# A gMLP and conv-FFN layer on eight cores: scales inside x's first tile, halo rows turned by VectorE, a last half tile stored in one piece

## The chip, the cores and the metric

The kernel runs on the 8 cores of one Trainium2 chip. Every core does the same program on its own 256 of the 2048 tokens; nothing is exchanged. The metric is the time of the slowest core in microseconds. The names of the engines are those of the profile: PE is TensorE's matmul, PEld its weight load, DVE VectorE, ACT ScalarE, POOL GpSimd, SP SyncE, which here only issues DMAs. A "q" behind an engine (SPq) is its instruction queue.

## The reference

With DEPTH = 1 the layer is mixer A, a chunked causal gMLP gate, then a feed-forward layer with a causal convolution of three taps, then a final norm. D = 1024, A's width 2048 in 4 groups, FFN width 2816.

```python
def mixer_gmlp(h, w_in, b_in, v_norm_g, w_s, b_s, w_out):
    z = jax.nn.gelu(h @ w_in + b_in)
    u, v = jnp.split(z, 2, axis=-1)
    v = rms_norm(v, v_norm_g)                      # over 2048
    v = v.reshape(bsz, s // 128, 128, 4, 512)
    ws = jnp.where(mask, w_s, 0)                   # causal, 128x128 per group
    v = jnp.einsum('gts,bcsgd->bctgd', ws, v) + b_s.T[:, :, None]
    return (u * v.reshape(bsz, s, 2048)) @ w_out

def conv_ffn(h, w_up, conv_w, conv_b, w_down):
    z = causal_dwconv(h @ w_up, conv_w) + conv_b
    g, v = jnp.split(z, 2, axis=-1)
    return (jax.nn.silu(g) * v) @ w_down

x = x + mixer_gmlp(rms_norm(x, a_norm_g), ...)
x = x + conv_ffn(rms_norm(x, ffn_norm_g), ...)
return rms_norm(x, final_norm_g)
```

## The kernel before

**Tiling.** A core needs its 256 tokens and the two tokens before them (the halo) for the three taps, so it works on a width WIDE = 258 with features on the partitions. The gate works in chunks of 128 tokens, so for the halo the whole chunk before is needed: x is held as 8 tiles (KT) of 128 features x 384 tokens (CH = 3 chunks). Every matmul operand is split into a high and a low part in fp32r, and each product is three matmuls (high x high, high x low, low x high): `product`, line 817 for nearly all of them, and `v_first`, line 923, for the first panels.

**The stream of weights.** All weights come as 117 panels of 128 x 1024 fp32, 512 KB each, in the order V (16 panels, numbers from 0), U (16, from U0 = 16), the product out of the gate (O0), FFN up (Z0) and down (D0). SP loads them into four slots of w_raw. ACT writes the high part w_hi (line 323), DVE the low part w_lo (line 480), PE uses them. The loops `for p in range(PANELS)` on ACT and DVE carry all other work of these engines between the splits, at fixed values of p; an engine does its instructions in the order written. The first three panels are loaded in two halves (lines 288 and 291), with x's tile 0 (line 280) between the halves of panel 0, so that PE may start on half a panel.

**The start.** Each core's ACT queue loads the scales (the two norms' weights as 16 columns, 8 KB) into `par` (line 356) and ACT waits for them before it converts the first weight half (line 368). DVE waits for scales and x tile 0, multiplies x by its scale (line 608) and takes the low part (line 599). PE warms up with 17 matmuls on zeros (line 930), then needs `first_x_ready` (line 608) and `first_hi_ready` (line 368), and for the second half of panel 0 `w_hi_ready` (line 370).

**The halo of the gate.** After the product of U tile 3 (MIX_LAG - 1), `halo_sums` computes per group of 512 features a 4 x 512 block in PSUM, tokens on 4 partitions (rows 0 and 1 one partial sum, 2 and 3 the other). The four blocks are copied into rows 0, 32, 64 and 96 of `halo_rows`, groups 0 and 2 by ACT (line 419), after gelu of U tile 3, groups 1 and 3 by DVE (line 692), ahead of its split of panel U0 + 7. One iteration later, behind mix(0), PE transposes `halo_rows` in four 128 x 128 pieces (`halo_turn`, line 890) into PSUM, and DVE sums and scales the result (`halo_drain`, lines 545 to 551), just before it drains the first mix. `mix(i)` (lines 867 and 868) is the gate's product for feature tile i, in PSUM banks 1, 2, 3, 0 in turn, the banks that held the halo sums; so mix(0) waits for the copy of group 1, mix(1) for 2, mix(2) for 3, and mix(3) for DVE's first two steps on the turned rows. From tile 4 on each U iteration of PE is one `features_out` of 24 matmuls and one mix of an earlier tile.

**The tail.** The down product of the second column half ends with token tile 0, then token tile 1. For each, ACT squares it out of PSUM with a running sum (line 468), DVE makes the mean (line 752), POOL the inverse root (line 766), DVE multiplies PSUM by root and weights in one instruction (line 758, for tile 1 in two pieces of 256 columns), and SP stores it (lines 310 and 314). The other column half was multiplied by its weights earlier (line 745); ACT scales it by the root (line 472) and stores it from its own queue.

Of the kernel before, what the change touches and what calls it, by code (L numbers as in the profile page):

```python
# [15 lines left out]
P = 128  # L16
# [3 lines left out]
PANEL = 1024  # L20


def program(nc, x_t, weights, scales, params, gate_bias, gate_w, v_bias, out_gain, out):
# [47 lines left out]
    with ctx:  # L71
# [7 lines left out]
        w_raw = sb("w_raw", [P, RAW, PANEL])  # L79
# [3 lines left out]
        x = sb("x", [P, KT, CH * P])  # L83
        wide_x = x[:, :, OWN:CH * P]
# [39 lines left out]
        par = sb("par", [P, 2 * KT + params.shape[1]])  # L124
        g_mix, g_ffn = par[:, 0:KT], par[:, KT:2 * KT]
        b_u, g_v = par[:, 2 * KT:2 * KT + AT], par[:, 2 * KT + AT:2 * KT + 2 * AT]
        at = 2 * KT + 2 * AT
# [53 lines left out]
        gains_loaded = sem("gains_loaded")  # L181
# [48 lines left out]
        halo_taken = [sem(f"halo_taken{g}") for g in range(GROUPS)]  # L230
# [42 lines left out]

        X2_WINDOWS = (0, P, WIDE - P)
# [3 lines left out]
        def _(sp):  # L278
            def load_x(k):
                sp.dma_start(x[:, k, :], x_t[k]).then_inc(x_loaded[k], 16)  # L280


            for p in range(PANELS):
                if 0 < p < KT:
                    load_x(p)
                if p < HALVED:
                    halves = weights[p].rearrange("q n -> (q n)").rearrange("(h q n) -> h q n", h=2, q=P)
                    sp.dma_start(w_raw[:, p, 0:COLS], halves[0]).then_inc(first_loaded[p], 16)
                    if p == 0:
                        load_x(p)  # L290
# [12 lines left out]
                if p == 2 * RAW + 3:  # L303
                    sp.dma_start(par[:, 2 * KT:], params).then_inc(par_loaded, 16)
# [6 lines left out]
            for part in range(2):  # L311
                cols = slice(part * HALF_COLS, (part + 1) * HALF_COLS)
                sp.wait_ge(y_done, 2 + part)
                sp.dma_start(out[P:2 * P, COLS:D][:, cols], y[:, 1, 1, cols]).then_inc(y_stored, 16)
            sp.wait_ge(y_stored, 5 * 16)

        @block.scalar
        def _(act):
# [28 lines left out]
            def x_hi(k):  # L347
                act.wait_ge(x_loaded[k], 16)
                nc.scalar.activation(xg[:, 0, k, :], x[:, k, :], ACT.Copy, scale=g_mix[:, k:k + 1]).then_inc(xg_hi_ready, 1)

            def square_x(k):
                if k == 0:
                    act.wait_ge(x_loaded[0], 16)
                nc.scalar.activation(x_sq[:, k, :], x[:, k, :], ACT.Square).then_inc(x_squared, 1)

            act.dma_start(par[:, 0:2 * KT], scales).then_inc(gains_loaded, 16)
# [5 lines left out]
            act.wait_ge(gains_loaded, 16)  # L362
# [13 lines left out]
            for p in range(PANELS):  # L376
# [6 lines left out]
                if m is not None:  # L383
                    act.wait_ge(x2_done, m + 1)
                    nc.scalar.activation(operand_b[:, 0, m, :], wide_x[:, m, :], ACT.Copy,
# [731 lines left out]
```

## Time and profile before

| | before |
|---|---|
| median of 3 runs | 374.73 us (374.65, 374.73 and one disturbed one of 416.63) |
| the profiled execution | 374.66 us |
| its span, slowest core | 372.9 us; all cores 372.2 to 372.9 |
| busy: PE, DVE, ACT, POOL | 364.7, 268.1, 215.5, 42.7 us |
| matmuls | 2501 |
| DMA | 65.3 MB, mean 175 GB/s |

The execution lasts 1.8 us longer than its span, which goes from the first to the last instruction of a core. The page says "PE 98%", but its matmuls are pipelined and their ends are modelled: consecutive ones overlap, and a mean of 0.28 us for a matmul doesn't mean that one ends each 0.28 us. The order of time is better read in the chain of waits, whose pieces follow each other without overlap. A row of the timeline or the chain begins with its start and its length in us; "x24" means that 24 like instructions are merged; what stands in brackets is the idle time before and what ended it. A row of the windows view has the stretch, its length, then for PE, PEld, DVE, ACT and POOL the busy us with the count of instructions, PE's granted clock (1.00 is full), the share of time that the DMA engines were busy, and GB/s. "DMA to landing" is the time from an issue to its completion.

### The profile page before, as it was taken

How to read it: one execution, taken by the hardware profiler on the slowest of the kernel's cores; microseconds unless marked ns; L12 is line 12 of the kernel's file. 1: busy time of each engine (PE TensorE's matmuls, PEld its weight loads, DVE VectorE, ACT ScalarE, POOL GpSimd, SP SyncE). 2: the span in 40 equal slices, each digit the busy share in tenths (PEclk: the TensorE clock that was granted, in tenths of full speed). 3: DMA queues.
4: the chain of work that ended last, by engine and by line, in shares of the span. 5: the costliest groups of instructions: out<-in, count | busy, mean ns of one | idle time of the engine just before them, and what ended most of it. 6: DMA issues, size and time to landing. Idle time of an engine off the chain costs nothing.

```text
span 372.9 us, 6376 instructions; the slowest of 8 cores (372.2 to 372.9 us)
## 1 busy us (share of the span) xinstructions
PE 364.7 (98%) x2501; PEld 338.8 (91%) x2501; DVE 268.1 (72%) x419; ACT 215.5 (58%) x350; POOL 42.7 (11%) x68
## 2 busy tenths in 40 slices
PE   7999999999999999999999999999999999999993
PEld 6888888898999999999999999999999998888882
DVE  3695558689677787556699999998888887445422
ACT  3762795788544644554485678766665656334413
POOL 1002104210232340020422000000000000000001
PEclk9999999999999999999999999999999999999998
DMA  7999534356655417665554456665555555555303
GB/s 174 316 292 252 193 112 112 115 168 175 220 172 175 165 59 212 187 213 179 175 165 163 149 196 195 211 221 173 182 195 188 169 182 170 208 175 169 112 2 113
DMA packets 19614, 65.29 MB, mean 175 GB/s; under 512 B 2304, under 2 KB 3712, under 8 KB 19456
## 3 DMA queue, kind: packets, MB, share of 16 engines
q1 hardware_dynamic: 19152, 64.34, 55.5%
q8 instruction: 20, 0.33, 0.4%
q10 hardware_dynamic: 432, 0.53, 0.4%
q14 instruction: 10, 0.08, 0.1%
HBM read 63.82 MB, written 1.05 MB: 174 GB/s over the span
## 4 chain that ended last, share of the span: by engine, by line
PE 95%; DMA 2%; issue 1%; ACT 0%; SPq 0%; DVE 0%; POOLq 0%; POOL 0%; DVEq 0%
PE ps L817 89%; PE ps L923 3%; DMA w_raw<-weights 2%; PE ps L867 1%; PE ps L868 1%; PE ps L1026 0%; PE ps L841 0%; PE ps L882 0%; PE ps L880 0%; PE ps L848 0%; ACT w_hi L370 0%; POOLq L71 0%; POOL r_out L766 0%; DVE scratch L758 0%; PE ps L890 0%
## 5 line engine op out<-in xcount | busy, mean ns | idle before, releaser
L480 DVE TENSOR_TENSOR w_lo<-w_raw,w_hi 128x1024 fp32r<-128x1024 f32 x111 | 137.3, 1240 | 64.6 <-ACT w_hi L323 64.3
L323 ACT ACTIVATE w_hi<-w_raw 128x1024 fp32r<-128x1024 f32 x111 | 116.7, 1054 | 89.0 <-PE ps L817 81.8
L817 PE MATMUL ps<-operand_a,w_hi 128*128 128x258 f32 x768 | 138.4, 282 | 0.0
L817 PEld LDWEIGHTS ps<-operand_a,w_hi 128*128 128x128 f32 x768 | 119.0, 189 | 0.0
L817 PE MATMUL ps<-operand_a,w_lo 128*128 128x258 f32 x384 | 108.8, 283 | 0.0
L817 PE MATMUL ps<-operand_b,w_hi 128*128 128x258 f32 x448 | 82.0, 284 | 0.0
L817 PEld LDWEIGHTS ps<-operand_a,w_lo 128*128 128x128 f32 x384 | 72.5, 189 | 0.0
L817 PEld LDWEIGHTS ps<-operand_b,w_hi 128*128 128x128 f32 x448 | 69.3, 189 | 0.3
L817 PE MATMUL ps<-operand_b,w_lo 128*128 128x258 f32 x224 | 63.1, 282 | 0.0
L817 PE MATMUL ps<-w_hi,operand_c 128*128 128x512 f32 x176 | 55.6, 395 | 0.0
L817 PE MATMUL ps<-w_hi,operand_a 128*128 128x512 f32 x156 | 49.2, 394 | 0.0
L817 PEld LDWEIGHTS ps<-operand_b,w_lo 128*128 128x128 f32 x224 | 42.2, 189 | 0.0
L817 PEld LDWEIGHTS ps<-w_hi,operand_c 128*128 128x128 f32 x176 | 33.2, 188 | 7.6
L817 PEld LDWEIGHTS ps<-w_hi,operand_a 128*128 128x128 f32 x156 | 29.6, 190 | 6.4
L817 PE MATMUL ps<-w_lo,operand_c 128*128 128x512 f32 x88 | 34.7, 394 | 0.0
L583 DVE SCALAR_TENSOR_TENSOR scratch<-ps,par,scratch 128x256 f32<-128x256 f32 x64 | 30.8, 481 | 1.1
L817 PE MATMUL ps<-w_lo,operand_a 128*128 128x512 f32 x78 | 30.9, 396 | 0.0
L772 POOL TENSOR_TENSOR normed<-x,r_wide 128x258 f32<-128x258 f32 x16 | 15.3, 961 | 47.4 <-DVE operand_b L519 25.9
L817 PEld LDWEIGHTS ps<-w_lo,operand_c 128*128 128x128 f32 x88 | 16.6, 188 | 3.8
L766 POOL TENSOR_TENSOR r_out<-mean_out,minus_half 128x1 f32<-128x1 f32 x2 | 1.1, 550 | 162.3 <-DVE mean_out L752 162.3
L817 PEld LDWEIGHTS ps<-w_lo,operand_a 128*128 128x128 f32 x78 | 14.7, 188 | 3.3
L441 ACT ACTIVATE scratch<-ps,par 128x256 f32<-128x256 f32 x32 | 17.5, 547 | 0.0
(104 smaller groups left out, 317.5 us busy)
## 6 DMA issues: line engine op xcount, KB each, us to landing
w_raw<-weights SPq DMA_DIRECT2D x111, 512.0 KB, 3.8
w_raw<-weights SPq DMA_DIRECT2D x6, 256.0 KB, 7.1
x<-x_t SPq DMA_DIRECT2D x8, 192.0 KB, 7.6
row<-v_bias SPq DMA_DIRECT2D x1, 1024.0 KB, 9.5
b_s<-gate_bias SPq DMA_DIRECT2D x1, 516.0 KB, 12.7
row<-out_gain SPq DMA_DIRECT2D x1, 512.0 KB, 6.1
out<-scratch ACTq DMA_DIRECT2D x2, 256.0 KB, 2.8
ws<-gate_w SPq DMA_DIRECT2D x1, 256.0 KB, 9.9
```

Of the source, the lines that this page charges most:

```text
L323: nc.scalar.activation(w_hi[:, p % SPLIT, :], w_raw[:, p % RAW, :], ACT.Copy).then_inc(w_hi_ready, 1)
L441: nc.scalar.activation(conv[:, i % 2, h, :], src, ACT.Identity, scale=conv_w[:, HALO, j:j + 1], bias=conv_b[:, j:j + 1]).then_inc(conv_beg ...
L480: nc.vector.tensor_tensor(w_lo[:, p % SPLIT, :], w_raw[:, p % RAW, :], w_hi[:, p % SPLIT, :].bitcast(f32), ALU.subtract).then_inc(w_ready, 1)
L583: nc.vector.scalar_tensor_tensor(out=into, in0=src[:, tap:tap + TOKENS], scalar=conv_w[:, tap, j:j + 1], in1=into, op0=ALU.mult, op1=ALU.a ...
L766: nc.gpsimd.tensor_tensor(dst, src, minus_half[:, 0:src.shape[-1]], ALU.pow).then_inc(root_ready, 1)
L772: nc.gpsimd.tensor_tensor(normed[:, nth % 2, :], wide_x[:, nth % KT, :], r_wide[:, which, :], ALU.mult).then_inc(normed_ready, 1)
L817: mm = nc.tensor.matmul(out_ap, left[l], right[r], start=first and n == 0, stop=last and n == 2)
L867: nc.tensor.matmul(ps[:, mix_bank(i), at:at + 2 * P], v_hi, ws_own[:, c - 1, g], start=True, stop=False)
L868: mm = nc.tensor.matmul(ps[:, mix_bank(i), at:at + P], v_lo, ws_own[:, c - 1, g, 0, :], start=False, stop=True)
L923: mm = nc.tensor.matmul(ps[:, v_bank(f, c), :], x_parts[c][l], w_parts[r], start=k == 0 and n == 0, stop=False)
```

## The change

Three edits in one.

*Start.* x, the scales and w_raw now lie in one tile `front`: x tiles in reverse order, so that tile 0 is the last, then the 16 columns of scales, then w_raw, which so begins 12352 bytes into the tile (3088 columns). A new input `first` has x's tile 0 with the scales at the end of each row, 400 columns, and is loaded by one DMA on SP's queue in the place of tile 0. ACT's own DMA and the semaphore `gains_loaded` are gone. ACT's first conversion waits for its weight half alone.

*Halo.* The copies no longer go by group: ACT copies groups 0 and 1 (`side` 0), DVE groups 2 and 3, each in four instructions of 4 rows x 256 elements (8 runs of 32, out of two PSUM banks), so that `halo_rows` holds 32-column blocks which a block-wise 32 x 32 transpose turns into the right place. Both stand one iteration earlier: at p = U0 + 2, ahead of the split of panel U0 + 6, where ACT waits for two halo sums and DVE for all four. DVE transposes the 128 x 512 rows into `squares` at the head of `halo_drain`. `halo_turn` is gone from PE. mix(0) waits for all eight copies, mix(1) to mix(3) for nothing of the halo.

*Tail.* For each token tile DVE multiplies PSUM by the weights right after the mean, while POOL computes the root, and then scales the result by the root in SBUF, in one instruction over 512 columns. The second tile is stored by one DMA of 256 KB.

```diff
-        w_raw = sb("w_raw", [P, RAW, PANEL])
+        front = sb("front", [P, KT * CH * P + 2 * KT + RAW * PANEL])
+        x = [front[:, (KT - 1 - k) * CH * P:(KT - k) * CH * P] for k in range(KT)]
+        at = KT * CH * P
+        g_mix, g_ffn = front[:, at:at + KT], front[:, at + KT:at + 2 * KT]
+        w_raw = front[:, at + 2 * KT:].rearrange("p (s n) -> p s n", s=RAW)
+        first_home = front[:, (KT - 1) * CH * P:at + 2 * KT]
...
+        def halo_block(side, q):
+            half = halo_rows[q * BLOCK:q * BLOCK + 2 * HALO, side * (COLS // 2):(side + 1) * (COLS // 2)]
+            return half.rearrange("r (i j) -> r i j", j=BLOCK)
+
+        def halo_features(side, q):
+            banks = ps[0:2 * HALO, side * (GROUPS // 2):(side + 1) * (GROUPS // 2), :]
+            return banks.rearrange("r b (t q j) -> r (b t) q j", q=P // BLOCK, j=BLOCK)[:, :, q, :]
...
                     if p == 0:
-                        load_x(p)
+                        sp.dma_start(first_home, first).then_inc(x_loaded[p], 16)
...
-            for part in range(2):
-                cols = slice(part * HALF_COLS, (part + 1) * HALF_COLS)
-                sp.wait_ge(y_done, 2 + part)
-                sp.dma_start(out[P:2 * P, COLS:D][:, cols], y[:, 1, 1, cols]).then_inc(y_stored, 16)
-            sp.wait_ge(y_stored, 5 * 16)
+            sp.wait_ge(y_done, 2)
+            sp.dma_start(out[P:2 * P, COLS:D], y[:, 1, 1, :]).then_inc(y_stored, 16)
+            sp.wait_ge(y_stored, 4 * 16)
...
-            act.dma_start(par[:, 0:2 * KT], scales).then_inc(gains_loaded, 16)
...
-            act.wait_ge(gains_loaded, 16)
...
+                if p == U0 + MIX_LAG - 2:
+                    act.wait_ge(rows_cleared, 1)
+                    act.wait_ge(halo_summed, GROUPS // 2)
+                    for q in range(P // BLOCK):
+                        nc.scalar.activation(halo_block(0, q), halo_features(0, q), ACT.Copy).then_inc(halo_taken[0], 1)
                 if p + SPLIT < PANELS:
                     split(p + SPLIT)
...
-                    if i == MIX_LAG - 1:
-                        act.wait_ge(rows_cleared, 1)
-                        for g in range(0, GROUPS, 2):
-                            act.wait_ge(halo_summed, g + 1)
-                            nc.scalar.activation(halo_rows[g * BLOCK:g * BLOCK + 2 * HALO, :],
-                                                 ps[0:2 * HALO, MIX_BANKS[g], :], ACT.Copy).then_inc(halo_taken[g], 1)
...
-                turned = ps[:, MIX_BANKS[0], :].rearrange("p (t g r) -> p g t r", t=per, g=GROUPS)
+                turned = squares[:, :].rearrange("p (g t r) -> p g t r", g=GROUPS, t=per)
...
+                for side in range(2):
+                    dve.wait_ge(halo_taken[side], P // BLOCK)
+                nc.vector.transpose(squares[:, :], halo_rows[:, :]).then_inc(halo_turned, 1)
...
-                if p == U0 + MIX_LAG - 1:
+                if p == U0 + MIX_LAG - 2:
                     dve.wait_ge(rows_cleared, 1)
-                    for g in range(1, GROUPS, 2):
-                        dve.wait_ge(halo_summed, g + 1)
-                        nc.vector.tensor_copy(halo_rows[g * BLOCK:g * BLOCK + 2 * HALO, :],
-                                              ps[0:2 * HALO, MIX_BANKS[g], :]).then_inc(halo_taken[g], 1)
+                    dve.wait_ge(halo_summed, GROUPS)
+                    for q in range(P // BLOCK):
+                        nc.vector.tensor_copy(halo_block(1, q), halo_features(1, q)).then_inc(halo_taken[1], 1)
...
+                nc.vector.tensor_tensor(y[:, c, 1, :], ps[:, D_BANKS[1][c], :], g_out[:, COLS:D],
+                                        ALU.mult).then_inc(y_gained, 1)
+                dve.wait_ge(y_gained, 3 + c)
                 dve.wait_ge(root_ready, 4 + c)
-                for part in range(1 + c):
-                    cols = slice(part * HALF_COLS, (part + 1) * HALF_COLS) if c else slice(0, COLS)
-                    nc.vector.scalar_tensor_tensor(out=y[:, c, 1, cols], in0=ps[:, D_BANKS[1][c], cols],
-                                                   scalar=r_out[:, c:c + 1], in1=g_out[:, COLS:D][:, cols],
-                                                   op0=ALU.mult, op1=ALU.mult).then_inc(y_done, 1)
+                nc.vector.tensor_scalar(y[:, c, 1, :], y[:, c, 1, :], r_out[:, c:c + 1], None,
+                                        ALU.mult).then_inc(y_done, 1)
...
-                if i < len(MIX_BANKS) - 1:
-                    pe.wait_ge(halo_taken[i + 1], 1)
-                elif i == len(MIX_BANKS) - 1:
-                    pe.wait_ge(halo_step, 2)
-                else:
+                if i == 0:
+                    for side in range(2):
+                        pe.wait_ge(halo_taken[side], P // BLOCK)
+                if i >= len(MIX_BANKS):
                     pe.wait_ge(mix_drained, i - len(MIX_BANKS) + 1)
...
-            def halo_turn():
...
-                if i == MIX_LAG:
-                    halo_turn()
```

## Rows read from the trace of the kernel before

**Rows 1.** the windows view, core 0; columns in the section on the profile

```profile
8.40:19.10 10.70, 10.67 (x46) 8.73 (x47) 6.97 (x11) 8.69 (x16) 0.00 (x0) 1.00 0.99 311
366.80:372.90 6.10, 0.00 (x0) 0.00 (x0) 1.03 (x3) 1.40 (x3) 0.55 (x1) 0.85 0.48 172
```

**Rows 2.** the page, part 4: shares of the chain of waits

```profile
PE 95%; DMA 2%; issue 1%; ACT 0%; SPq 0%; DVE 0%; POOLq 0%; POOL 0%; DVEq 0%
```

**Rows 3.** the chain of waits, start, core 0 (start us, us, what)

```profile
1.72 5.92 DMA w_raw<-weights
...
8.43 10.68 PE ps L923 x45
19.11 12.49 PE ps L817 x54
```

**Rows 4.** the timeline of the tail, core 0 (start us, us, then what)

```profile
367.51 0.16 DVE L752 SCALAR_TENSOR_TENSOR mean_out<-ss_out,ss_out_half 128x1 f32<-128x1 f32 x1 [1.20 <-ACT squares L468]
367.75 0.55 POOL L766 TENSOR_TENSOR r_out<-mean_out,minus_half 128x1 f32<-128x1 f32 x1 [2.23 <-DVE mean_out L752]
368.34 0.88 DVE L758 SCALAR_TENSOR_TENSOR scratch<-ps,r_out,row 128x256 f32<-128x256 f32 x2 [0.67 <-POOL r_out L766]
...
368.86 0.82 SPq L314 DMA_DIRECT2D out<-scratch  x2
369.09 0.34 ACTq L474 DMA_DIRECT2D out<-scratch  x1
```

**Rows 5.** the timeline of the start, core 0

```profile
4.00 0.63 ACT L368 ACTIVATE w_hi<-w_raw 128x512 fp32r<-128x512 f32 x1 [1.25 <-DMA par<-scales]
...
4.31 0.42 DVE L608 TENSOR_SCALAR operand_a<-x,par 128x384 fp32r<-128x384 f32 x1 [2.96 <-DMA x<-x_t]
```

**Rows 6.** the chain of waits, start, core 4

```profile
18.36 12.49 PE ps L817 x54
```

**Rows 7.** the chain of waits around the halo sums, core 0

```profile
86.59 0.23 PE ps L880
...
87.52 2.87 PE ps L817 x24
...
90.79 0.45 PE ps L890 x4
91.25 2.88 PE ps L817 x24
...
94.53 2.93 PE ps L817 x24
```

**Rows 8.** the timeline around the halo copies, ACT and DVE, core 0

```profile
88.94 1.18 ACT L419 ACTIVATE halo_rows<-ps 4x512 f32<-4x512 f32 x2
90.48 1.06 ACT L323 ACTIVATE w_hi<-w_raw 128x1024 fp32r<-128x1024 f32 x1 [0.36 <-PE ps L817]
...
95.31 1.24 DVE L480 TENSOR_TENSOR w_lo<-w_raw,w_hi 128x1024 fp32r<-128x1024 f32 x1 [0.82 <-ACT w_hi L323]
```

**Rows 9.** instruction groups of DVE by form (busy us, mean ns | idle before)

```profile
L692 DVE COPY halo_rows<-ps 4x512 f32<-4x512 f32 x2 | 1.4, 682 | 0.1
L745 DVE TENSOR_TENSOR scratch<-ps,row 128x512 f32<-128x512 f32 x2 | 1.3, 684 | 0.0
...
L608 DVE TENSOR_SCALAR operand_a<-x,par 128x384 fp32r<-128x384 f32 x1 | 0.4, 420 | 3.0 <-DMA x<-x_t 3.0
...
L643 DVE COPY r_wide<-ps 128x256 f32<-128x256 f32 x1 | 0.4, 417 | 0.0
```

**Rows 10.** line L314, the last half tile's two stores, core 0

```profile
DMA to landing us min/median/max: 1.9/2.6/3.3
```

**Rows 11.** DMA issues by line, 256 KB stores (size, us to landing)

```profile
out<-scratch ACTq DMA_DIRECT2D x2, 256.0 KB, 2.8
out<-scratch SPq DMA_DIRECT2D x1, 256.0 KB, 3.1
```

**Rows 12.** the timeline of DVE, low half of weight panel 3

```profile
16.36 1.23 DVE L480 TENSOR_TENSOR w_lo<-w_raw,w_hi 128x1024 fp32r<-128x1024 f32 x1 [1.19 <-ACT w_hi L323]
```

More of the change, by code:

```diff
@@ L20, with program @@
 PANEL = 1024
-def program(nc, x_t, weights, scales, params, gate_bias, gate_w, v_bias, out_gain, out):
+def program(nc, x_t, weights, first, params, gate_bias, gate_w, v_bias, out_gain, out):
     f32 = mybir.dt.float32
@@ L76, in sem @@
             return ctx.enter_context(nc.semaphore(name))
-        w_raw = sb("w_raw", [P, RAW, PANEL])
+        front = sb("front", [P, KT * CH * P + 2 * KT + RAW * PANEL])
[4 more added lines that the diff above has]
+        first_home = front[:, (KT - 1) * CH * P:at + 2 * KT]
         w_hi = sb("w_hi", [P, SPLIT, PANEL], f32r)
         w_lo = sb("w_lo", [P, SPLIT, PANEL], f32r)
-        x = sb("x", [P, KT, CH * P])
-        wide_x = x[:, :, OWN:CH * P]
+        wide_x = [tile[:, OWN:CH * P] for tile in x]
         operand_a = sb("operand_a", [P, 2, AT * WIDE], f32r)
@@ L229, in program @@
         halo_summed = sem("halo_summed")
-        halo_taken = [sem(f"halo_taken{g}") for g in range(GROUPS)]
+        halo_taken = [sem(f"halo_taken{side}") for side in range(2)]
         halo_turned = sem("halo_turned")
@@ L348, in x_hi @@
                 act.wait_ge(x_loaded[k], 16)
-                nc.scalar.activation(xg[:, 0, k, :], x[:, k, :], ACT.Copy, scale=g_mix[:, k:k + 1]).then_inc(xg_hi_ready, 1)
+                nc.scalar.activation(xg[:, 0, k, :], x[k], ACT.Copy, scale=g_mix[:, k:k + 1]).then_inc(xg_hi_ready, 1)
             def square_x(k):
                 if k == 0:
-                    act.wait_ge(x_loaded[0], 16)
-                nc.scalar.activation(x_sq[:, k, :], x[:, k, :], ACT.Square).then_inc(x_squared, 1)
-            act.dma_start(par[:, 0:2 * KT], scales).then_inc(gains_loaded, 16)
+                    act.wait_ge(first_loaded[0], 16)
+                nc.scalar.activation(x_sq[:, k, :], x[k], ACT.Square).then_inc(x_squared, 1)
             act.wait_ge(constants, 2)
@@ L598, in x_lo @@
                     dve.wait_ge(first_x_ready, 1)
-                nc.vector.scalar_tensor_tensor(out=xg[:, 1, k, :], in0=x[:, k, :], scalar=g_mix[:, k:k + 1],
+                nc.vector.scalar_tensor_tensor(out=xg[:, 1, k, :], in0=x[k], scalar=g_mix[:, k:k + 1],
                                                in1=xg[:, 0, k, :].bitcast(f32), op0=ALU.mult,
@@ L771, in normed_tiles @@
                         pool.wait_ge(h_ready, nth - 1)
-                    nc.gpsimd.tensor_tensor(normed[:, nth % 2, :], wide_x[:, nth % KT, :], r_wide[:, which, :],
+                    nc.gpsimd.tensor_tensor(normed[:, nth % 2, :], wide_x[nth % KT], r_wide[:, which, :],
                                             ALU.mult).then_inc(normed_ready, 1)
@@ L883, in halo_sums @@
                                      start=False, stop=True).then_inc(halo_summed, 1)
-            def halo_turn():
-                for g in range(GROUPS):
-                    pe.wait_ge(halo_taken[g], 1)
-                for t in range(COLS // P):
-                    mm = nc.tensor.matmul(ps[:, MIX_BANKS[0], t * P:(t + 1) * P], halo_rows[:, t * P:(t + 1) * P],
-                                          ident[:, :], start=True, stop=True, is_transpose=True)
-                mm.then_inc(halo_turned, 1)
             def v_step(p, f, k, t):
@@ L1026, in _ @@
                         nc.tensor.matmul(ps[:, D_BANKS[half][c], m * P:(m + 1) * P],
[L1027 removed]
+                                         x[half * (COLS // P) + m][:, (c + 1) * P:(c + 2) * P], ident[:, :],
                                          start=m == 0, stop=False, is_transpose=True)
@@ L1104 @@
             "x_t": np.ascontiguousarray(rows.T.reshape(kt, P, tokens + P)),
-            "weights": weights, "scales": scales,
+            "weights": weights,
+            "first": np.ascontiguousarray(np.concatenate(
+                [rows[:, :P].T, scales], axis=1)),
             "params": np.ascontiguousarray(np.concatenate(small + [past], axis=1)),
```

24 lines of the change are left out of this document (10 added, 14 removed).

## The prediction

> **What bounds the kernel now.** I read the cores view first, for whether this execution is disturbed: no core stands apart (the table above has their spans), so a gain has to come on all eight, since the slowest counts. Then the windows: from 8.4 to 19.1 us PE is busy for 10.67 of 10.70 us at a granted clock of 1.00, the higher level, 2.4 GHz, and after 366.8 it does nothing [rows 1]. The page's chain of waits puts 95% of the span on PE [rows 2]. TensorE is thus the bound: an instruction taken out of its stream counts in full, while ACT, DVE and DMA count only where PE waits for them. The chain in order of time says where PE is not running [rows 3]. There are two places. Up to 8.43 us it waits for data. After its last matmul comes a tail of about 6 us of square, mean, root, scaling and store [rows 4]. So the change can act in three places: the start, PE's stream in the middle, the tail.
>
> **Start: scales in x's first tile.** Removed: ACT's issue of the scales, their 8 KB on its queue, and ACT's and DVE's wait for them. Added: 64 bytes on each of the 128 rows of the first x load, on SP's queue, so these 8 KB now stand ahead of the second weight half there; at the 311 GB/s of [rows 1] that is 0.03 us. ACT starts its first conversion at 4.00, when the scales land; it may now start when the first weight half is there. But who waits for that? PE's first matmul needs this conversion (ends 4.63) and also DVE's L608, which waits for x until 4.31 and ends at 4.73 [rows 5]. x is the later one. And PE's first group is not what sets the rest: PE stops again until the second weight half has landed, 7.64, and ACT has converted it; it goes on at 8.43 [rows 3]. The removed wait hides behind x, and x behind the second half. I take 0. Bounds: on core 4, where the landings fall well, the first L817 matmul starts at 18.36 instead of 19.11 [rows 3, 6]. So 0.75 is what a start can be worth on one core; for the slowest of eight I allow 0.4 gained, and 0.2 lost.
>
> **Middle: the transposes leave TensorE.** Removed from PE: the four transposes of L890, 0.45 us of its chain from 90.79. The L817 group behind them takes 2.88 instead of the 2.93 of a group behind a mix, so 0.05 comes back [rows 7]. Checked another way: the two rounds from 87.52 to 94.53 take 7.01; the new ones would be 2.87 + 0.40 and 2.93 + 0.40, that is 6.60 (0.40 is a mix: 2.87 after 87.52 is 90.39, and the next piece starts at 90.79). Gain: 0.41 us, as long as PE doesn't wait.
>
> Does it? mix(0) starts at 90.39 and now waits for all eight copies. ACT's four stand ahead of its split(U0 + 6) and wait for the second halo sum, done at 86.59 [rows 7]. One 4x512 copy takes ACT 0.59, four of half the length between 4 x 0.29 and 4 x 0.59, so they end between 87.8 and 89.0 [rows 8]. DVE waits for the fourth sum, 87.52 [rows 7]. A 4x512 copy takes it 0.68 and a 128x256 one from PSUM 0.42 [rows 9]. I take 0.42, the row of the same length: 87.5 + 1.7 = 89.2, and 90.3 with 0.68. Both lie before 90.39. The cover is 1.2 us by my value, 0.1 by the bound.
>
> Queued behind ACT's early wait are the split of panel U0 + 6, the gelus of U tiles 2 and 3 and the split of U0 + 7; behind DVE's, the low halves of those panels. ACT does two copies' worth of work either way, but gains up to 1.2 us of it (four at 0.59), has 0.36 idle before 90.48 [rows 8], and so is up to about 1 us late there. PE needs panel U0 + 6 and gelu 2 first at 94.1, by the new count; at worst they are ready at 89.0 + 1.06 + 1.24 = 91.3. DVE in addition gets the 32x32-block transpose of 128x512, which no row shows. Bounds: a 512-element operation, 0.68, and the 1024-element subtraction, 1.24 [rows 8, 9]; I take 0.7. It delays the four halo_drain steps and mix_drain(0). The 0.82 that DVE idles before 95.31 takes most of that up [rows 8], and the drain's next reader on PE is mix(4), some 9 us later. Nothing reaches PE.
>
> **Tail: one store, the weights beside the root.** Now, for the second token tile: mean 367.51 to 367.67, root 367.75 to 368.30, DVE's two products 368.34 to 369.22, SP's two stores 368.86 to 369.68 and so the later one issued near 369.27, ACT's at 369.09 [rows 4]. The SP pair takes 1.9 and 3.3 us to land [rows 10]: the later one is done at 369.27 + 3.3 = 372.6, which is what the span of 372.9 ends with. New: the product with the weights, L745's kind, 0.68 [rows 9], starts right behind the mean, 367.7, and ends at 368.35, as the root arrives. The root covers it; without that cover it would cost 0.68. Then a scaling of 128x512 from SBUF; L608, the same operation on 128x384, takes 0.42, so 0.42 x 4/3 = 0.56 at most if all of it grows with the length, and 0.5 as I take it [rows 9]; 0.68 is the far bound, that of a two-input product. It ends at 368.87, and SP issues 256 KB at 368.9. The first tile's store of that size, issued beside ACT's, took 3.1 us, ACT's 2.8 [rows 11]. So 368.9 + 3.1 = 372.0 and 369.09 + 2.8 = 371.9, or 372.2 if ACT's is now the one served last. Gain 0.4 to 0.6 by these; I take 0.35, since the 512 KB that both stores move are the same. Bounds: 0, if those bytes alone set the end, and 0.6.
>
> **Sum.** 0 + 0.41 + 0.35 = 0.76 us. The profiled execution took 374.66 with its span of 372.9; 374.66 - 0.76 = 373.9. The median of the runs, 374.73, is 0.07 higher, which I leave out. About 2% (7.5 us) is what a measurement of this kernel can tell from no change, so my forecast counts as the same.
>
> **Rivals.** (A, slower) The loads at the start get slower. w_raw now begins 12352 bytes into the common tile, 64 past a multiple of 256, for every panel. DMA is busy 0.99 of 8.4 to 19.1 [rows 1], so a lower rate shows at once in landings. DVE finishes panel 3 at 17.59, having taken up its wait for ACT's half of it [rows 12]; PE turns to it when its L923 pieces are done, 19.11 [rows 3], and I count 1.1 us of cover, not 1.5, since the chain's pieces begin late by a matmul. That stands against some 15.9 us since the load of 1.72. It decides from 7% slower loads; at 13% PE is 0.95 late and the time is 374.85; at 20% it is 376.0. For it: only the offset. Against it: the rows stay 4 KB. The Trainium skill, "DMA: Bandwidth & Descriptors", on how a descriptor splits into transactions, says that one which doesn't start at a multiple of 256 bytes also pays for the bytes below its start. By that rule a 4 KB row would pay for 64 more, an estimated 1.6%, 0.25 us late at panel 3 and so inside the cover; no row here has such an offset. Chance 0.08.
>
> (B) The tail gives nothing: 374.66 - 0.41 = 374.25. For it: both versions end with 512 KB from two queues. Against it: a landing comes 2.8 to 3.1 after its issue even for a store that has them half to itself, so latency counts more than bytes. Chance 0.2. (C) The copies become mix(0)'s wait. DVE's would need over 0.72 each; at 0.82 the 0.41 is used up: 374.3. Speaks for it: the 0.68 row lies close. Chance 0.06. (D) The start follows the earlier ACT and the freed queue, 0.4: 373.5. Chance 0.11. The forecast as summed, within 0.3: 0.55.
>
> The range runs from 373.2 (D with the best tail gives 373.25) to 374.85 (A at 13%; B with a start 0.2 worse gives 374.45). Faster by over 2%: 0.01, PE having no 7.5 us of idle time to give back. Slower by over 2%: 0.01, a stall that no row hints at. Same: 0.98.
>
> **What would show it.** PE's chain without L890 and a plain round of 3.33 in its place; no PE idle before mix(0); DVE's last halo copy ending 1.7 after its first starts; the transpose near 0.7. At the end the product covered by the root, the scaling near 0.5, one SP store issued 2.1 us after PE's end, where the later of two was issued 2.5 after it, landing 3.1 later. At the start the first L817 matmul near 19.1 on the slowest cores. I am wrong if PE waits anywhere after 8.5 us, if the scaling takes 0.68 or more, or if the last store still lands 5.8 us after PE's end.

## The result, and the profile after

| | before | after |
|---|---|---|
| median | 374.73 us (12 runs) | 373.99 us (12 runs) |
| ratio, 95% interval | | 0.9979 [0.9969, 0.9988] |
| profiled execution, span of its slowest core | 374.66, 372.9 us | 373.84, 372.1 us |
| spans of its cores, mean | 372.2 to 372.9, 372.60 | 370.8 to 372.1, 371.61 |
| matmuls | 2501 | 2497 |

The ratio is -0.79 us, the medians differ by 0.74, the profiled executions by 0.82: faster by two tenths of a per cent, and by the bound of 2% the same. 373.9 was forecast. In some executions the cores of one or both dies run at a granted clock near 0.92, some 4% slower, or lower still; ratios leave those out, and where a whole group of runs was like that I compare the spans of the undisturbed cores alone.

The mean core lost 0.99 us. To place it I cut each core's stream at four events of the profile and took means over the cores:

| stretch, us | before | after |
|---|---|---|
| start to the first halo sum | 85.51 | 85.28 |
| halo sums to the first transposes ahead of the down product (303.7 in before) | 218.13 | 217.69 |
| from there to the last square | 63.12 | 63.18 |
| last square to the end of the span | 5.84 | 5.46 |

So 0.23 at the start, 0.44 in the middle, 0.38 in the tail, and 0.06 given back between the middle and the tail. The middle, in the chain of waits of core 3, the slowest:

```profile
87.36 2.87 PE ps L822 x24
90.23 0.12 PE ps L871
90.35 0.06 PE ps L872
90.41 0.17 PE ps L871
90.58 0.06 PE ps L872
90.64 2.93 PE ps L822 x24
...
93.97 2.93 PE ps L822 x24
```

From 87.36 to 93.97 two rounds take 6.61 us, where [rows 7] has 7.01 from 87.52 to 94.53. The four transposes are gone, and mix(0), lines 871 and 872, starts the moment the product ends. The timeline shows why: first ACT, then DVE.

```profile
86.53 1.57 ACT L409 ACTIVATE halo_rows<-ps 4x256 f32<-4x256 f32 x4 [0.85 <-PE ps L886]
88.13 1.06 ACT L331 ACTIVATE w_hi<-front 128x1024 fp32r<-128x1024 f32 x1
...
93.67 1.06 ACT L331 ACTIVATE w_hi<-front 128x1024 fp32r<-128x1024 f32 x1 [1.49 <-PE ps L822]
```

```profile
87.47 1.75 DVE L698 COPY halo_rows<-ps 4x256 f32<-4x256 f32 x4 [0.80 <-PE ps L886]
89.25 3.82 DVE L484 TENSOR_TENSOR w_lo<-front,w_hi 128x1024 fp32r<-128x1024 f32 x3
92.99 0.70 DVE L550 STREAM_TRANSPOSE squares<-halo_rows 128x512 f32<-128x512 f32 x1
```

ACT's copies end at 88.10, DVE's at 89.22, and mix(0) starts at 90.23: 1.0 us of cover. The transpose takes 0.70, and ACT is idle again, 1.49 us of it, before 93.67. Now the tail, by the timeline of core 3, and the landings of SP's store (line 322) and of ACT's two (line 478):

```profile
366.11 0.40 PE L822 MATMUL ps<-w_hi,operand_c 128*128 128x512 f32 x1
366.55 0.60 ACT L472 ACTIVATE squares<-ps 128x512 f32<-128x512 f32 x1 [0.54 <-PE ps L822]
...
367.27 0.16 DVE L757 SCALAR_TENSOR_TENSOR mean_out<-ss_out,ss_out_half 128x1 f32<-128x1 f32 x1 [1.42 <-ACT squares L472]
367.35 0.68 DVE L760 TENSOR_TENSOR scratch<-ps,row 128x512 f32<-128x512 f32 x1
367.51 0.55 POOL L771 TENSOR_TENSOR r_out<-mean_out,minus_half 128x1 f32<-128x1 f32 x1 [2.26 <-DVE mean_out L757]
368.10 0.72 ACT L476 ACTIVATE scratch<-scratch,r_out 128x512 f32<-128x512 f32 x1 [0.86 <-POOL r_out L771]
368.17 0.48 DVE L764 TENSOR_SCALAR scratch<-scratch,r_out 128x512 f32<-128x512 f32 x1
368.68 0.34 SPq L322 DMA_DIRECT2D out<-scratch  x1
368.85 0.34 ACTq L478 DMA_DIRECT2D out<-scratch  x1
```

```profile
DMA to landing us min/median/max: 2.5/2.5/2.5
...
DMA to landing us min/median/max: 2.8/2.8/2.9
```

The product with the weights ends at 368.03, inside the root's 368.06. SP's store is issued 2.17 us after PE's last matmul and lands 2.5 later, at 371.2. ACT's is issued 0.17 behind it, takes 2.8 to 2.9, and ends the span. In before it was the second store of SP that did [rows 4, 10].

The start, core 3:

```profile
3.98 0.63 ACT L373 ACTIVATE w_hi<-front 128x512 fp32r<-128x512 f32 x1 [1.67 <-DMA front<-weights]
...
4.59 0.42 DVE L614 TENSOR_SCALAR operand_a<-front 128x384 fp32r<-128x384 f32 x1 [3.23 <-DMA front<-first]
...
6.41 0.63 ACT L375 ACTIVATE w_hi<-front 128x512 fp32r<-128x512 f32 x1 [1.81 <-DMA front<-weights]
```

ACT waits for its weights instead of the scales, and x is again the later one, at 4.59 (4.31 in [rows 5]). What no step of the prediction named stands further on. Page part 4, then the chain of core 3, then the waits of PE on core 6 from 8.5 us on (us in total, times, the longest):

```profile
PE 88%; DMA 5%; DVE 1%; issue 1%; ACT 1%; SPq 1%; POOLq 0%; POOL 0%
```

```profile
22.18 10.17 DMA front<-weights
...
32.37 1.07 ACT w_hi L331
...
35.32 0.67 DVE operand_c L497 x3
...
36.02 0.51 PE ps L853 x2
36.53 23.57 PE ps L822 x102
```

```profile
PE ps L853 <- DVE operand_c L497: 1.0, 1, 1.0
```

At 36 us PE needs the norm's roots spread over a diagonal (line 853). DVE makes that diagonal behind its split of a panel, which ACT could convert only once it had landed, at 32.35. So PE waits: 0.28 us on core 3, 0.7 on core 4, 1.0 on core 6. On no core of the profile before does it, but the cover there is small: on core 0 the diagonal is ready 0.38 us before PE comes to it.

### The profile page after: what moved, and what is told of

Same layout as the page of the kernel before. It is cut to its first block, busy times and chain, and to the rows that moved or that the text cites. A ratio compares the mean times of both kernels' runs of the same rounds, so it can differ in the third digit from the quotient of the medians.

```text
span 372.1 us, 6373 instructions; the slowest of 8 cores (370.8 to 372.1 us)
## 1 busy us (share of the span) xinstructions
PE 365.0 (98%) x2497; PEld 338.7 (91%) x2497; DVE 269.6 (72%) x423; ACT 216.0 (58%) x352; POOL 43.4 (12%) x68
## 3 DMA queue, kind: packets, MB, share of 16 engines
HBM read 63.82 MB, written 1.05 MB: 174 GB/s over the span
## 4 chain that ended last, share of the span: by engine, by line
PE 88%; DMA 5%; DVE 1%; issue 1%; ACT 1%; SPq 1%; POOLq 0%; POOL 0%
PE ps L822 85%; DMA front<-weights 5%; PE ps L871 1%; ACT w_hi L331 1%; DVE w_lo L484 1%; PE ps L872 1%; PE ps L1019 0%; SPq L290 0%; SPq L301 0%; SPq L298 0%; PE ps L853 0%; PE ps L886 0%; PE ps L884 0%; ACT scratch L362 0%; DVE scratch L598 0%
## 5 line engine op out<-in xcount | busy, mean ns | idle before, releaser
L484 DVE TENSOR_TENSOR w_lo<-front,w_hi 128x1024 fp32r<-128x1024 f32 x111 | 137.7, 1243 | 62.0 <-ACT w_hi L331 61.3
L331 ACT ACTIVATE w_hi<-front 128x1024 fp32r<-128x1024 f32 x111 | 116.7, 1054 | 87.6 <-PE ps L822 82.8
L777 POOL TENSOR_TENSOR normed<-front,r_wide 128x258 f32<-128x258 f32 x16 | 15.9, 1000 | 47.8 <-DVE operand_b L523 25.9
```

The costliest lines, as they stand in the source:

```text
L331: nc.scalar.activation(w_hi[:, p % SPLIT, :], w_raw[:, p % RAW, :], ACT.Copy).then_inc(w_hi_ready, 1)
L484: nc.vector.tensor_tensor(w_lo[:, p % SPLIT, :], w_raw[:, p % RAW, :], w_hi[:, p % SPLIT, :].bitcast(f32), ALU.subtract).then_inc(w_ready, 1)
L777: nc.gpsimd.tensor_tensor(normed[:, nth % 2, :], wide_x[nth % KT], r_wide[:, which, :], ALU.mult).then_inc(normed_ready, 1)
```

## The experiments

Two theories beside the forecast, which says that each part acts by its own term (0, 0.41, 0.35): that the gain is the middle alone, with start and tail hidden, and that the common tile costs time by its offset. The first group takes the parts one at a time.

**The halo alone** (before, with the edit of the halo and nothing else):

```diff
+                nc.vector.transpose(squares[:, :], halo_rows[:, :]).then_inc(halo_turned, 1)
-                if i == MIX_LAG:
-                    halo_turn()
```

> The halo edit alone, on the kernel before. My theory: TensorE loses four transposes, 0.41 us off the round in its chain (3.73 to 3.28 and then 3.33, net 0.41), nothing else moves; time 374.7 - 0.4 = 374.3, a ratio of 0.9989. Rival 'given back': the pace of the last 120 matmuls, which took 28.0 us in all eight cores of the changed kernel and 27.9 in all eight of the one before, goes with the shorter instruction stream of TensorE; then 28.0 shows here too and the gain is 0.3.

**The tail alone**:

```diff
+                nc.vector.tensor_tensor(y[:, c, 1, :], ps[:, D_BANKS[1][c], :], g_out[:, COLS:D],
+                                        ALU.mult).then_inc(y_gained, 1)
+            sp.dma_start(out[P:2 * P, COLS:D], y[:, 1, 1, :]).then_inc(y_stored, 16)
```

> The tail edit alone, on the kernel before. My theory: the last store is issued 0.4 us earlier against TensorE's end (2.1 instead of 2.5 after it) and the span ends 0.4 earlier: 374.3, ratio 0.9989. Rival 'bytes set the end': the same 512 KB leave from two queues, nothing is gained, ratio 1.000. The last 120 matmuls take 27.9 us if their slower pace belongs to the halo edit.

**The start alone**:

```diff
-            act.wait_ge(gains_loaded, 16)
+                        sp.dma_start(first_home, first).then_inc(x_loaded[p], 16)
```

> The start edit alone (common tile, scales at the end of the first x rows), on the kernel before. My theory: ACT may start earlier but x and the second weight half still set TensorE's start; ratio 1.000 within 0.1%, the halo sums start at 85.5 on average over the cores as before. Rival 'the start follows': the cores' halo sums start 0.2 to 0.4 earlier on average, as the changed kernel's mean of 85.28 against 85.51 hints, ratio 0.9992. Rival 'offset slows the loads': ratio above 1.001 and weight panels 3 and 4 landing later than 15.3 and 18.0.

**The whole change, with w_raw moved to a multiple of 256 bytes**:

```diff
-        w_raw = front[:, at + 2 * KT:].rearrange("p (s n) -> p s n", s=RAW)
+        w_raw = front[:, at + 2 * KT + 48:].rearrange("p (s n) -> p s n", s=RAW)
```

> The changed kernel with 48 unused columns between the scales and w_raw, so that each weight row starts at a multiple of 256 bytes again. My theory: no difference to the changed kernel (ratio to the kernel before 0.998, the DMA rate from 8.4 to 19.1 us the same within 2%). Rival 'the offset costs': the rate rises by 1.6% or more and the time falls by 0.1 to 0.3 us below that of the changed kernel.

Measured, as the mean span of the undisturbed cores of all executions on that chip, with its standard error (18 to 30 cores each; nearly every execution had disturbed ones, so there is no ratio for this group):

| kernel | mean span, us | against before |
|---|---|---|
| before | 372.26 ± 0.08 | |
| halo alone | 371.68 ± 0.07 | -0.58 ± 0.11 |
| tail alone | 372.05 ± 0.05 | -0.21 ± 0.10 |
| start alone | 372.30 ± 0.07 | +0.04 ± 0.11 |
| all, aligned | 371.61 ± 0.08 | -0.65 ± 0.11 |

The halo carries most of it, and its stretch (halo sums to down) says the same with less noise: 217.64 against 218.13, that is 0.49, where tail alone and start alone have 218.13. Core 1 of the halo kernel:

```profile
86.56 2.87 PE ps L826 x24
...
89.83 2.93 PE ps L826 x24
...
93.17 1.86 PE ps L826 x15
```

The two rounds take 6.61 again. The start alone, which has the offset, is worth nothing that can be seen, and so the offset costs nothing that can be seen. The tail's sign is right and its size is uncertain. The aligned kernel is at -0.65; the whole change with the offset did not run on this chip, and on another (below) it is at -0.57, the same within the error.

The rival "given back" of the halo's expectation looked at the last 120 matmuls. They take 28.04 to 28.06 us on every core of the kernel before and of the halo alone, so it isn't the halo that slows them. On three of eight cores of the changed kernel, and on three of the start alone, they take 28.17. In all profiles together 28.17 shows on 20 of 56 cores with the common tile at its offset, on none of 48 cores without the tile, and on none of the 8 of the aligned kernel. What slows them is open; it is 0.12 us on such a core.

**The tail's two halves**, each in before: one store behind the old single instruction, and the weights beside the root with the old two stores.

```diff
-            for part in range(2):
+            sp.wait_ge(y_done, 2)
+            sp.dma_start(out[P:2 * P, COLS:D], y[:, 1, 1, :]).then_inc(y_stored, 16)
```

> On the kernel before, only the store in one piece: the product with root and weights runs over 512 columns in one instruction, 0.75 us, after the root, and one store of 256 KB follows. Theory 'latency from the last issue': the issue comes at 368.34 + 0.75 = 369.1, 0.15 before the later of the two stores of before, so 0.1 to 0.2 is gained. Rival 'the second store in the queue is what lands late': the whole 0.4 of the tail is gained, ratio 0.9989. Rival 'bytes': nothing.

```diff
+                nc.vector.tensor_tensor(y[:, c, 1, :], ps[:, D_BANKS[1][c], :], g_out[:, COLS:D],
+                                        ALU.mult).then_inc(y_gained, 1)
+                    nc.vector.tensor_scalar(y[:, c, 1, cols], y[:, c, 1, cols], r_out[:, c:c + 1], None,
+                                            ALU.mult).then_inc(y_done, 1)
```

> On the kernel before, only the weights applied beside the root: the scaling by the root in two pieces of 256 columns, 0.35 us each, and the two stores as before. Theory 'latency from the last issue': the pieces end at 368.7 and 369.0, SP issues at 368.7 and 369.1 (an issue takes 0.4), the later store is issued 0.15 earlier than before and 0.1 to 0.2 is gained. Rival 'the first piece counts': nothing changes, ratio 1.000.

Ratios 0.9999 [0.9986, 1.0013] and 0.9996 [0.9986, 1.0006]: in the whole time neither shows. From the last square to the end they take 5.60 and 5.73 us, against 5.84 of before and 5.46 of the whole change: about 0.2 and 0.1. The timeline of the one-store kernel, core 0, shows what is left:

```profile
368.30 0.75 DVE L755 SCALAR_TENSOR_TENSOR scratch<-ps,r_out,row 128x512 f32<-128x512 f32 x1 [0.67 <-POOL r_out L763]
369.05 0.36 ACTq L472 DMA_DIRECT2D out<-scratch  x1
369.08 0.34 SPq L312 DMA_DIRECT2D out<-scratch  x1
```

One product of 512 columns takes 0.75 where the two of 256 took 0.88, so the single store goes out 0.13 ahead of the later of the two. With both edits of the tail the scaling takes 0.48 instead, and the order of the queues turns round: SP issues first, and ACT's store ends the kernel.

**Is the cover before mix(0) real?** In the changed kernel DVE does its four copies twice, the first time into `squares`, where nothing reads them:

```diff
+                        nc.vector.tensor_copy(squares[q * BLOCK:q * BLOCK + 2 * HALO, 0:COLS // 2]
+                                              .rearrange("r (i j) -> r i j", j=BLOCK), halo_features(1, q))
+                    for q in range(P // BLOCK):
```

> The changed kernel with DVE's four halo copies made a second time, to a dummy place, ahead of the real ones. Theory 'cover of 1.0 us': DVE's copies end at 87.47 + 8 x 0.44 = 91.0, mix(0) would start at 90.23, so TensorE waits for 0.8 us before it, and the time rises by 0.8 over the changed kernel's, to 374.8. Rival 'no cover needed': no wait shows and the time stays at 374.0.

Ratio to before 1.0011 [1.0001, 1.0021]; the mean core is at +0.44 us, where the changed kernel is below before. The gain of the halo is more than used up. DVE, then the chain, core 4:

```profile
88.74 1.70 DVE L698 COPY squares<-ps 4x256 f32<-4x256 f32 x4 [1.63 <-PE ps L889]
90.45 1.75 DVE L701 COPY halo_rows<-ps 4x256 f32<-4x256 f32 x4
```

```profile
88.64 2.87 PE ps L825 x24
91.51 0.80 issue
92.31 0.36 PE ps L874
```

The copies end at 92.20, 0.69 behind the product's end, and PE stands still for 0.80; then the first piece of the mix takes 0.36 instead of 0.12. All eight cores show this 0.8. So 1.70 us more on DVE cost 1.05 here (the two rounds take 7.66) and 1.13 in the stretch of the mean core, more than the 0.69 by which the copies are late: a wait of PE has a price of its own, about 0.35 beside the lateness. The rival in which the copies become mix(0)'s wait is thus a real mechanism. It only starts 1.0 us further out than where the kernel stands.

**Copies where they stood before**, one iteration later, all else as changed:

```diff
-                if p == U0 + MIX_LAG - 2:
+                if p == U0 + MIX_LAG - 1:
```

> The changed kernel with the copies where they were before, one iteration later on ACT (after the gelu of U tile 3) and on DVE (behind the split of panel U0 + 6). Theory: ACT's copies then run from 88.9 to 90.4 and DVE's from 88.6 to 90.4, mix(0) waits for 0.1 to 0.3 us, and so most of the 0.41 is kept: time 374.2. Rival 'sooner was needed': the wait is over 0.4 and eats the gain, 374.5 or more. Rival 'nothing': no wait, 374.0.

Ratio 0.9983 [0.9973, 0.9993], mean core -0.57. The changed kernel itself did not run on this chip, so these say only that a gain is left. The chain of core 6, and PE's wait as core 0 lists it:

```profile
89.83 0.38 ACT halo_rows L424
...
90.26 0.39 PE ps L871
...
94.29 1.75 PE ps L822 x14
```

```profile
PE ps L871 <- ACT halo_rows L424: 0.2, 1, 0.2
```

On core 6 the product's last matmul ends at 90.17 and ACT's last copy at 90.21. The profile lists a wait on two cores only, of 0.2, but the two rounds show more (from the first matmul of one product to that of the next but one). They take 6.61 on every core of the changed kernel; here they take 6.61 on three cores, 6.85 on one, and 7.00 to 7.08 on four (7.00 on core 6), as much as the 7.01 of before. On core 6 the first piece of the mix takes 0.39 instead of 0.12, behind a copy that is only 0.04 late. In the middle stretch the mean core loses 0.31 against the changed kernel (218.00 against 217.69). So "sooner" is part of the gain: the turn on DVE gives 0.40 where the copies are early, and half of the cores lose all of it where they are not.

**The changed kernel again, and each of the other parts taken out of it**, on a third chip (the edits are the hunks of the change, reversed):

```diff
+            act.dma_start(par[:, 0:2 * KT], scales).then_inc(gains_loaded, 16)
+            act.wait_ge(gains_loaded, 16)
```

> The changed kernel itself, as the reference of this group on one chip. Expected: ratio to the kernel before 0.9975 to 0.998, the mean over undisturbed cores 0.9 to 1.0 us below that of the kernel before, as in its first measurement (spans 371.6 against 372.6).

> The changed kernel without the start edit (halo and tail edits stay). My recorded theory: the start is worth 0, so time and span equal those of the changed kernel within 0.1. Rival 'the start follows the landings': over 30 undisturbed cores without and 28 with the start edit, the first line-L817 weight load of TensorE came at 18.48 and 18.20, x landed 0.24 earlier and the second half 0.25 earlier, so this kernel is 0.25 to 0.3 us slower than the changed one.

```diff
+            for part in range(2):
+                cols = slice(part * HALF_COLS, (part + 1) * HALF_COLS)
+                sp.wait_ge(y_done, 2 + part)
```

> The changed kernel without the tail edit. My theory: the stretch from the last square to the span's end is 5.8 us instead of 5.5, so 0.3 to 0.35 slower than the changed kernel. Rival 'the offset of the tiles shortened the tail': the start edit alone had 5.6 there, so only 0.15 is lost.

| kernel | ratio, 95% interval | mean span of undisturbed cores, us |
|---|---|---|
| before | 1 | 372.43 ± 0.04 |
| all of the change | 0.9992 [0.9966, 1.0018] | 371.86 ± 0.06 |
| without the start | 1.0002 [0.9987, 1.0017] | 371.76 ± 0.06 |
| without the tail | 0.9983 [0.9968, 0.9999] | 371.95 ± 0.05 |

The time of the slowest core is too coarse here. By the mean core the change is worth 0.57 on this chip, the start -0.10 ± 0.08 (without it the core is if anything shorter), the tail 0.09 ± 0.08. For the whole change 0.9 to 1.0 had been expected, from a single execution of each kernel. The surprise is the tail: taking its edit out should have given back 0.35. The stretch from the last square to the end is 5.49 us in that kernel, as short as the 5.51 of the whole change. Its core 3:

```profile
369.61 0.88 DVE L765 SCALAR_TENSOR_TENSOR scratch<-ps,r_out,row 128x256 f32<-128x256 f32 x2 [0.67 <-POOL r_out L773]
370.12 0.82 SPq L324 DMA_DIRECT2D out<-scratch  x2
370.37 0.34 ACTq L480 DMA_DIRECT2D out<-scratch  x1
```

Instructions and issues stand exactly as in [rows 4]; only the landing differs. The later SP store takes 2.5 to 2.9 us on its eight cores, against 2.8 to 3.3 in before. The kernel with the start alone has that too (2.5 to 2.7, stretch 5.47), and the kernel without the start, which keeps the tail's edit, has 5.47 as well. So the common tile (or the lack of ACT's early load) shortens the last landing by some 0.3, and the edit of the tail shortens the same stretch by another way; each gives the 0.35 alone, and together they give 0.38, not 0.7. In the whole time the start alone doesn't show that gain (+0.04 ± 0.11 above), and why it doesn't is open. Which of the things that the start edit moves does it (the place of the tiles in SBUF, that of the inputs in memory, ACT's queue) was not taken apart and stays open.

**Why is an earlier start worth so little?** The profiles at hand answer a part of that. Over their undisturbed cores (the aligned kernel's profile has none, the second queue's is left out) I read when the first matmul behind the v_first pieces starts (line 817 or 822), and when the norm's spread does (line 853 of after):

| mean, us | first matmul behind v_first | norm's spread | cores where PE waits for the spread |
|---|---|---|---|
| scales apart (38 cores) | 18.65 | 36.08 | 4 |
| scales in x's tile (44 cores) | 18.55 | 36.04 | 9 |

These are 0.10 ± 0.10 and 0.04 ± 0.10 apart. Two cores of the kernel without the tail weigh on this: they come to the first event at 20.2 and 20.6, because their first matmuls follow each other about every 0.45 us until 9.7 and 10.6, and every 0.23 after that; their clock record has the full level only from there. Without these two the lower row is 18.46 and 35.97, that is 0.19 and 0.12 ahead of the upper one, with errors of 0.08.

The stretch between the two events takes 17.3 us when PE runs through. It doesn't where the diagonal is late: of the 25 cores that began before 18.4 us ten waited, of the 57 later ones three. What decides is the weight panel ahead of the diagonal. On the 13 cores that waited ACT began on it, as it landed, 13.7 to 15.0 us after the first event; on the others 12.7 to 13.9 us after. An early core has less cover for a late landing, but many have enough. The profile of the kernel without the start edit, core 0, has the same wait:

```profile
PE ps L855 <- DVE operand_c L498: 1.1, 1, 1.1
```

It comes from an early core and a late landing, not from the change. In the profiled execution of after, the mean core reached the first of these events 0.61 us ahead of before (18.18 against 18.79) and the second only 0.27 ahead (35.84 against 36.11), and 0.23 is what the table above still has at 85 us. The repeats on the third chip have none of it (first halo sum within 0.03 of each other with and without the start edit): that 0.23 is scatter of the start.

**A second queue at the start**, to see whether the loads there can be hurried: ACT's queue, now free, takes the second half of panel 0.

```diff
+            act.dma_start(w_raw[:, 0, COLS:PANEL], halves[1]).then_inc(w_loaded[0], 16)
```

> The changed kernel with the second half of weight panel 0 loaded from ACT's queue at the very start instead of third on SP's. Theory 'a second queue disturbs the first': it shares the DMA engines from the first byte, x and the first half land up to 0.5 later, TensorE's first matmul is later, and the time is 0 to 0.3 above the changed kernel's. Rival 'the second half is the bound': it lands 1 us earlier, the stop of TensorE between the halves goes, and the time falls by 0.2 to 0.4 below it.

Ratio 1.008 [1.0061, 1.01]. The timeline of core 3, its slowest:

```profile
5.26 0.63 ACT L377 ACTIVATE w_hi<-front 128x512 fp32r<-128x512 f32 x1 [2.52 <-DMA front<-weights]
6.05 0.63 ACT L379 ACTIVATE w_hi<-front 128x512 fp32r<-128x512 f32 x1 [0.16 <-DMA front<-weights]
...
7.60 0.42 DVE L618 TENSOR_SCALAR operand_a<-front 128x384 fp32r<-128x384 f32 x1 [6.25 <-DMA front<-first]
```

The second half comes sooner (6.05; 6.41 in after), but x comes at 7.60 instead of 4.59, and PE's first piece follows at 8.07. Over the cores x is 2.1 us late, the first matmul behind the v_first pieces 2.5 on average and up to 4.9 (23.4), and the kernel about 3, where 0 to 0.3 was expected.

The lateness of x is only a part of it. The cores fall into two groups: where x landed by 6.3 us, that first matmul starts at 18.8 to 19.4; where it landed at 6.9 or later, at 21.6 to 23.4. On these four cores PE runs a part of its first pieces at half the pace. The windows view of core 4, where PE had stood idle from 5.1 to 7.4 us, shows the clock beside the count of matmuls:

```profile
8.20:11.50 3.30, 3.30 (x9) 2.62 (x9) 2.72 (x5) 2.46 (x5) 0.00 (x0) 0.50 1.00 304
11.60:15.00 3.40, 3.40 (x16) 2.77 (x15) 2.44 (x5) 2.29 (x6) 0.00 (x0) 1.00 1.01 329
```

The granted clock was at its lower level, 1.2 GHz, in the first stretch and at 2.4 GHz in the second. On the other three cores the record has the full level only from 13.3 to 14.0 us on. This delay is no longer inside any cover.

## Why the prediction was right, and where not

*Time.* 373.9 forecast, 373.99 measured, within 373.2 to 374.85. On the third chip the mean core gained 0.57, so 0.76 is at the upper edge of what repeats. That the slowest core came out within 0.1 is in part luck: the cores of this one execution lie 1.3 us apart.

*Middle, 0.41.* Right in size and mechanism: 6.61 for the two rounds, as worked out, 0.44 to 0.49 in the stretch and 0.58 ± 0.11 in the whole when done alone. DVE's copies took 1.75 together where 1.7 was taken, ended at 89.22 (forecast 89.2), and the cover was 1.0 (forecast 1.2; PE comes to mix(0) 0.16 earlier on this core, DVE's end doesn't move). ACT's took 0.39 each, within the bounds of 0.29 and 0.59, and closer to the half. The transpose took 0.70, as taken. The lateness was absorbed where it was said to be, in the idle time ahead of the next splits. That the copies stand an iteration earlier is needed for it: in their old place five of eight cores lose 0.24 to 0.47 of the gain.

*Tail, 0.35.* In the profile the stretch shrank by 0.38, and the steps up to the issue came as forecast: product covered, scaling 0.48 for 0.5, issue 2.17 behind PE's end for 2.1. The landing was mis-sized: 3.1 was taken for SP's store, from the first tile's [rows 11], and it is 2.0 to 2.6 over the cores. With 3.1 SP's would end the span; in fact ACT's does, 2.5 to 3.0 behind an issue that no edit touched. That case was in the text only as an alternative (372.2). And the 0.35 is not a term that can be added freely: beside the start edit the tail edit is worth 0.09 ± 0.08, as its removal showed. Rival B, a tail worth nothing, described that second measurement better than the forecast did.

The scaling of 128x512 at 0.48 against 0.42 for 128x384 (L764 and L614 above) is 0.06 for 128 more columns, about 0.5 ns each. The Trainium skill, "VectorE: DVE Perf Modes", "Mode 2×_2P — use both read ports for one tensor", says that a `tensor_scalar` in SBUF may read through both ports and so reach twice the rate in fp32 too, and that `tensor_tensor` may not; the trace agrees: the `tensor_tensor` of DVE's split, all in SBUF, takes 0.69 for 512 columns (L621 of after) and 1.23 for 1024 (L484), so 1.05 ns for each of the 512 more. (L760 with its 0.68 for 512 columns has two inputs too, but reads one of them from PSUM, so it doesn't separate the two.) That is why it pays to split the fused instruction: the dear half goes under the root, the cheap one stays.

*Start, 0.* Right in size, within 0.1. The reason given was half of it. That the removed wait hides behind x the rows confirm. That x hides behind the second half holds on some cores only: PE stops between the halves on six of eight cores of before, but in the profile after on core 7 alone. But the step that said "0.75 is what a start can be worth on one core" failed. Such a head start can meet the wait at 36 us, as on three cores of the profile after, and of 0.61 at 18 us 0.27 were left. For the same reason "I am wrong if PE waits after 8.5 us" came true on three cores, with up to 1.0 us, at a place that I had not looked at. I had taken PE's unbroken run on core 0 for room on every core, where the cover was 0.38. The rival with 0.4 from the start had this against it, and I hadn't seen it.

*Rival A, slower loads.* Refuted as a cost. From 8.4 to 19.1 us core 3 of after moved 317 GB/s, core 0 of before 311 [rows 1]:

```profile
8.40:19.10 10.70, 10.70 (x48) 8.72 (x47) 7.07 (x10) 8.46 (x15) 0.00 (x0) 1.00 0.99 317
```

The aligned kernel gained nothing that can be seen over the others. The 1.6% that, by the prediction's estimate, the Trainium skill's rule in "DMA: Bandwidth & Descriptors", "How a descriptor splits into AXI transactions", would have cost is smaller than the spread of this row over the undisturbed cores (293 to 328). Their means are 313.8 ± 1.0 GB/s over 38 cores without the offset and 311.5 ± 0.9 over 44 with it, 0.7% apart, so these runs neither show it nor exclude it; they show that it doesn't matter here. *Rival C* was the right mechanism with too little behind it: it begins when the copies end 1.0 us later, and an iteration later it took back all of the 0.41 on four of eight cores.

## What to carry to other kernels

An instruction that leaves the stream of the engine that bounds the kernel is worth its own time and can be counted from the chain of waits, here to within 0.1 us; one that moves onto another engine is free only while that engine's cover lasts, and a wait that breaks through costs more than its length. A head start is worth little until the next places where the engine meets a load or another engine have been followed on every core: look for the next wait that would come, not only for those that are there. Two edits that shorten the same stretch don't add, so measure each also by taking it out of the whole.

## What was not expected of the hardware

- A wait of PE in the middle of its stream costs some 0.35 us beside the lateness: the copies were 0.69 late, PE stood for 0.80, and the first piece of the mix behind it took 0.36 instead of 0.12. A copy only 0.04 late cost 0.39, and the profile listed no wait there. Lateness is counted here from the modelled end of the product's last matmul; with no wait the mix's first matmul starts 0.17 ahead of that end (90.07 and 90.24 on core 3 of after), so about half of the price is this overlap.
- Where PE stood idle for long before its first pieces, these ran at the lower granted clock: 0.50 from 8.2 to 11.5 us on core 4 of the kernel with the second queue, behind 2.3 us of idle time, with 9 matmuls in 3.3 us where the next stretch has 16 in 3.4.
- Of two 256 KB stores issued 0.17 us apart on two queues, the first took 2.0 to 2.6 us and the second 2.5 to 3.0; in the one-store kernel, where ACT issues first by 0.03, SP's took 2.7 to 3.0 and ended some 0.2 behind ACT's. The store that I expected to be the last to land was not; a tail has to be summed for each of its stores.
- The last landing was 0.3 us shorter with the start edit, with the same instructions and issues behind it. The cause is open.
- A 256 KB load given to a second queue at 0.82 us, 0.4 ahead of x's on the first, made x land at 6.6 us on average where it was 4.5, and at 7.57 on the worst core.
- Eight fp32 copies of 4x256 out of PSUM took 0.39 us each on ACT and 0.44 on DVE, and a 32x32-block transpose of 128x512 in fp32 0.70 us, as much as a copy of 512 columns (0.68, [rows 9]).
